# Hybrid decoder block on eight cores: spreading the cumulated decays by matmul into PSUM instead of by a broadcast load

## The chip, the cores and the metric

The kernel runs on the 8 cores of one Trainium2 chip. Every core runs the same program on its own inputs. The metric is the device time in microseconds of the slowest core. Before the change it is 882.32 us, the median of 3 runs (880.84 to 885.07).

## The reference

One layer, 2048 tokens, 1024 features, all in float32. A wide input projection feeds three causal mixers: a gated delta rule (4 heads of 128), a differential softmax attention with a distance penalty (4 heads), and a short gated convolution. Their outputs are gated, projected, merged and projected again. The change lies in the first mixer, whose part for each head and chunk is

```python
g = jnp.cumsum(to_chunks(g), axis=-1)                    # log decays, cumulated in the chunk
tril = jnp.tril(jnp.ones((GDN_CHUNK, GDN_CHUNK), bool))
strict = jnp.tril(jnp.ones((GDN_CHUNK, GDN_CHUNK), bool), k=-1)
decay = jnp.exp(jnp.where(tril, g[..., :, None] - g[..., None, :], -jnp.inf))
lower = jnp.where(strict, jnp.einsum('bhncd,bhnsd->bhncs', k_beta, k) * decay, 0.0)
```

followed by a triangular solve with `unit_lower = lower + I` and a scan over the chunks. The kernel uses chunks of 128 tokens, so there are 16 (TILES).

## The kernel before, in words

Each core computes 256 of the 2048 output rows (its own rows), but the keys and values of all tokens up to them, so the first half of the program is the same on every core. The order of the work on each engine is written out by hand, engine by engine, with semaphores between them. All matmuls of the projections split both operands in a high and a low part and take three products (mm3, lines 973 to 977). The stages, with their place on core 7 in the profiled execution:

- **Early blocks** (to about 105 us): x is loaded and split into xT_hi and xT_lo; the first two units of the projection are computed.
- **Full units** (to about 222 us): a unit is 128 columns of the projection, in four blocks of 512 tokens (full_block, line 984). A block is 24 matmuls of 512 columns. Units k and v are convolved by the DVE.
- **Tables** (between the units): the per-token decays g, their cumulated sums `tab["cum"]` and others, 64 columns each (16 chunks by 4 heads). `table_rows` (line 1894) copies the transposed cumulated sums into cum_rows_sb, and ScalarE stores them to HBM as cum_rows (line 1487).
- **Beats** (222 to about 423 us): the last 8 units (attention's keys K and values V) have 32 blocks, and each is one beat n, counted from 0. Beside the block of beat n each engine does a piece of the chunks, with c = n - GRAM_FROM = n - 2 for the newest chunk:
  - TensorE (lines 1059 to 1071): the full block; then four transposes of the keys kT(c) into bank 5 (L1068), then four gram products of the keys into bank 6 + c % 2 (L981), which first wait until the DVE's product of chunk c - 2 has freed that bank (C["low"]).
  - ScalarE (lines 1507 to 1528): copies the transposed keys to ktok_a(c), squares them four times into per-token sums, takes a logarithm; then the factors of chunk c - 1 and the four exponentials of dec(c - 1), exp(log_coef - dec), once GpSimd has added the mask. Then it rounds and stores the block's K or V.
  - GpSimd (lines 887 to 892): waits for the loaded dec(c), adds mask_lo to it in place (counted by C["cumM"]); then the low parts of the K block and of weights.
  - DVE (lines 1956 to 1979): log_coef of chunk c - 1, then chunk_low(c - 2): gram product times dec, in place in dec; then it evacuates block n (take_block). In beats 13 to 18 and 20 to 27 it also inverts the 32x32 diagonal blocks of chunks 0 to 7 and 8 to 15 (inverse_rows, small products and reductions, inv_prod and inv_Tt).
  - SP (lines 700 to 720): loads and stores, in this order within a beat.

The order on SP sets much of what follows, since each issue waits in turn:

```python
if rb == 0 and u + 1 < len(FULL):
    load_wide(WIDE.index(u + 1))        # w_full, 512 KB
if 0 < c + 1 < TILES:
    load_gram(c + 1)                    # kT(c+1); then dec(c+1), broadcast of cum_rows, 256 KB
if c == BATCH + 2:
    load_blocks(0)                      # four inv_L loads, c = 10, beat 12
if 0 <= c - 1 < TILES:
    store_ktok(c - 1)
if 0 <= c - 2 < TILES:
    store_low(c - 2)                    # low_all <- dec
```

kT(c + 1) waits for the gram products of chunk c - 1. Its buffers are two, those of dec four (DECS), those of ktok_a two. load_blocks(1) follows in beat 19, when all products are stored. The blocks of units from the fourth on go round five PSUM banks, 0 to 4 (BEAT_BANKS).

- **Own blocks, chunk scan, attention, merge** (from 423 us): the own rows' projection, the 16 steps of the scan with the inverses, attention and the output. This part loads cum_rows once more for the own chunks (line 765) and the change leaves it alone.

Of the kernel before, what the change touches and what calls it, by code (L numbers as in the profile page):

```python
# [21 lines left out]
F32 = mybir.dt.float32  # L22
# [64 lines left out]
BLOCKS = [(u, rb) for rb in range(RB) for u in range(2)] + [(u, rb) for u in range(2, len(FULL)) for rb in range(RB)]  # L87
BLOCK_AT = {ur: n for n, ur in enumerate(BLOCKS)}

EARLY_BANKS, BEAT_BANKS = 3, 5  # L90
AB_BANK = 3
UNIT_END = [BLOCK_AT[(u, RB - 1)] + 1 for u in range(len(FULL))]

# [96 lines left out]
def build(nc, x_pieces, x_own, consts_in, vecs_in, w_full, w_ab_in, w_own, alibi_in, a_log, dt_bias, lam_vecs,  # L190
          norm_post, w_branch, w_out, out):
    with ExitStack() as ctx:
# [6 lines left out]
        def need(e, s, n):  # L199

            if n > 0:
                e.wait_ge(s, n)
# [4 lines left out]
        class Room:  # L207
# [5 lines left out]
            def __call__(self, name, shape, dt=F32):  # L213
# [7 lines left out]


        keep = Room(BASE)
        consts = keep("consts", [P, 6, P])
        ident, ones, triu, mask_lo, mask_up, pair32 = [consts[:, n, :] for n in range(6)]
        vec = keep("vec", [P, VECS])
        diff_w = keep("diff_w", [P, 1])
        lam_s = keep("lam_s", [P, 4])
        neg_lam = keep("neg_lam", [P, 1])
        head_in = keep("head_in", [P, 2, H])  # L230
        tab = {n: keep("tab_" + n, [P, TILES * H]) for n in
               ("g", "cum", "ncum", "tot", "e_last", "k_decay", "lnb", "cumlnb", "ss", "lnss")}
        ab_exp = keep("ab_exp", [P, TILES, 2 * H])
        log_coef = keep("log_coef", [P, TILES, 2 * H])
        coef = keep("coef", [P, TILES, 2 * H])
        neg_coef = ab_exp[:, :, 0:H]
        GATE_AT = keep.at
# [3 lines left out]
        cum_rows_sb = keep("cum_rows_sb", [TILES * H, P])  # L241
        w_ab = keep("w_ab", [P, KT, 4 * H], F32R)
        w_ab_raw = keep("w_ab_raw", [P, KT, 2 * H])
        rs_own = keep("rs_own", [P, R])
        eps = vec[:, VEC_EPS:VEC_EPS + 1]

# [175 lines left out]
        def dram(name, shape):  # L422
            return nc.dram_tensor(name, shape, F32, kind="Internal").ap()
# [2 lines left out]
        k_parts = dram("k_parts", (2, H, P, SEQ))  # L426
        v_saved = dram("v_saved", (H, P, SEQ))
        cum_rows = dram("cum_rows", (TILES, H, P))
        low_all = dram("low_all", (TILES, H, P, P))

        diag = dram("diag", (TILES // BATCH, SUBS, BATCH, 2, H, SUB, SUB))
# [142 lines left out]
        def _(sp):  # L574
# [82 lines left out]
            def load_gram(c):  # L657

                need(sp, C["gram"], c - 1)
                if c == DECS // 2:  # L660
                    sp.wait_ge(conv_done, CONVS.index(LAST_SECOND) + 1)
                sp.dma_start(kT[c % 2][:, :, :], kv_saved[0:H, :, c * P:(c + 1) * P].rearrange("u p r -> p u r")
                             ).then_inc(kT_ld[c % 2], 16)
                need(sp, C["cumM"], c - 1)
                need(sp, low_st[c % 2], 16 * (c // 2 - 1))
                sp.dma_start(dec[c % DECS][:, :, :], cum_rows[c].partition_broadcast(P)).then_inc(cumB_ld[c % 2], 16)

            def store_ktok(c):
                sp.wait_ge(C["ktok"], c + 1)
# [25 lines left out]
            sp.wait_ge(tab_mm, 1)  # L695
            for u in KEYS_U:
                sp.wait_ge(stored[slot(u)], stored_after[u])
            sp.wait_ge(cum_stored, 16)
            load_gram(0)
            for n, (u, rb) in enumerate(BEATS):  # L700
                if rb == 0 and u + 1 < len(FULL):
# [152 lines left out]
        def _(pool):  # L854
# [30 lines left out]
            for g in range(2, WIDE.index(BEAT_UNIT) + 1):  # L885
                wide_low(g)
            for n, (u, rb) in enumerate(BEATS):
                c = n - GRAM_FROM
                if 0 <= c < TILES:

                    pool.wait_ge(cumB_ld[c % 2], 16 * (c // 2 + 1))
                    tt(dec[c % DECS][:, :, :], dec[c % DECS][:, :, :], per_head(mask_lo), ALU.add).then_inc(C["cumM"], 1)
                if n < K_BEATS:

                    part, high = raw[0][:, GDN_CONV - 1:][:, rb * R:(rb + 1) * R], stage[0][:, rb * R:(rb + 1) * R]
                    pool.wait_ge(staged, len(CONVS) + n + 1)
                    tt(part.bitcast(F32R), part, high, ALU.subtract).then_inc(k_low, 1)
                if rb == 1 and u + 1 < len(FULL):
                    wide_low(WIDE.index(u + 1))
# [72 lines left out]
        def _(pe):  # L972
# [64 lines left out]
            for u in range(2, BEAT_UNIT):  # L1037
# [16 lines left out]
                if u == AB + 4:  # L1054
                    pe.wait_ge(tab_v, 6)
                    pe.transpose(bank[7][0:n_tab, 2 * n_tab:2 * n_tab + P], tab["cum"][:, :], ident).then_inc(tab_mm, 1)

            pe.wait_ge(tab_v, 9)
            for n, (u, rb) in enumerate(BEATS):
                full_block(u, rb)  # L1060
                c = n - GRAM_FROM
                if 0 <= c < TILES:

                    pe.wait_ge(kT_ld[c % 2], 16 * (c // 2 + 1))
                    need(pe, C["ktok"], c)
                    need(pe, C["squares"], H * c)
                    for h in range(H):
                        last = pe.transpose(bank[5][:, h * P:(h + 1) * P], kT[c % 2][:, h, :], ident)  # L1068
                    last.then_inc(C["kT_turn"], 1)
                    need(pe, C["low"], c - 1)  # L1070
                    heads(bank[6 + c % 2], kT[c % 2], kT[c % 2]).then_inc(C["gram"], 1)
# [279 lines left out]
        def _(act):  # L1351
# [122 lines left out]
            for u in range(BEAT_UNIT):  # L1474
                if u == AB + 2:

                    act.wait_ge(tab_v, 2)
                    f(t_abs, ab_sum[:, :, :], ACT.Abs).then_inc(tab_a, 1)
                    exp_ln_set()
                    act.wait_ge(tab_a, 2)  # L1480
                    f(t_abs, t_abs, ACT.Exp, scale=-1.0).then_inc(tab_a, 1)
                    f(head_in[:, 0, :], head_in[:, 0, :], ACT.Exp).then_inc(tab_a, 1)
                    act.wait_ge(tab_a, 4)
                    f(t_abs, t_abs, ACT.Ln, bias=ones[:, 0:1]).then_inc(tab_a, 1)
                if u == AB + 5:
                    act.wait_ge(tab_v, 9)
                    act.dma_start(cum_rows.rearrange("c h r -> (c h) r"), cum_rows_sb[:, :]).then_inc(cum_stored, 16)
                full_unit(u)
                if u + 3 <= BEAT_UNIT + 1:
                    wide_high(u + 3)  # L1490
                if u == AB + 1:
                    act.wait_ge(tab_mm, 1)
                    f(ab_cols[:, :, :], bank[7][:, 0:TILES * 4 * H].rearrange("p (c e) -> p c e", e=4 * H), ACT.Copy
                      ).then_inc(tab_a, 1)
# [2 lines left out]
            act.wait_ge(tab_v, 8)  # L1497
            f(tab["e_last"][:, :], tab["tot"][:, :], ACT.Exp).then_inc(tab_a, 1)
            f(tab["k_decay"][:, :], tab["k_decay"][:, :], ACT.Exp).then_inc(tab_a, 1)

            def invert_turn(b):

# [4 lines left out]
            for n, (u, rb) in enumerate(BEATS):  # L1507
# [13 lines left out]
                if 0 <= c < TILES:  # L1521
                    act.wait_ge(C["logc"], c + 1)
                    f(coef[:, c, :], log_coef[:, c, :], ACT.Exp).then_inc(C["coef"], 1)
                    act.wait_ge(C["cumM"], c + 1)
                    for h in range(H):
                        last = f(dec[c % DECS][:, h, :], dec[c % DECS][:, h, :], ACT.Exp, scale=-1.0,
                                 bias=log_coef[:, c, h:h + 1])
                    last.then_inc(C["dec"], 1)
                if rb == 1 and BEAT_UNIT < u < len(FULL) - 1:
# [224 lines left out]
        def _(dve):  # L1754
# [139 lines left out]
            def table_rows():  # L1894
                n = TILES * H
                dve.wait_ge(tab_mm, 3)
                dve.tensor_copy(cum_rows_sb[:, :], bank[7][0:n, 2 * n:2 * n + P]).then_inc(tab_v, 1)

            tables = {(AB + 2, 2): table_sums, (AB + 3, 1): table_logs, (AB + 4, 1): table_cums, (AB + 5, 1): table_rows}
            for u in range(2, BEAT_UNIT):  # L1900
# [389 lines left out]
```

## Time and profile before

| | |
|---|---|
| median of 3 runs | 882.32 us (880.84 to 885.07) |
| profiled execution, its own time | 883.97 us |
| span of its slowest core (7) | 882.1 us |
| TensorE (PE) busy on it | 824.2 us, 93% |
| weight loads (PEld) | 720.2 us, 82% |
| DVE / ScalarE (ACT) / GpSimd (POOL) busy | 500.9 / 354.0 / 384.0 us |
| chain that ended last, by engine | PE 67%, DMA 12%, DVE 10%, SP's queue 4% |
| DMA | 145.7 MB, 165 GB/s in the mean |

The span is from the first to the last instruction of one core; the device time has about 2 us more around it. A busy TensorE says only that matmuls were in flight: they overlap, so the distance between the starts of two of them is what one costs. In the timeline, "[2.60 <-DMA kT<-kv_saved]" reads: the engine stood idle for 2.60 us, and what ended it was the landing of that DMA. SPq is the queue of SP that issues DMAs. Lines are those of the kernel before.

### The profile page before, as it was taken

What the parts mean: (1) busy time and instruction counts of PE and PEld (TensorE: products, weight loads), DVE (VectorE), ACT (ScalarE), POOL (GpSimd) and SP (SyncE); (2) the same over time, 40 slices, a digit from 0 to 9 for tenths busy, and PEclk for the clock granted to TensorE, in tenths of its full rate; (3) what the DMA queues carried; (4) which work ended last, traced back from release to release, by engine and by line L of the source; (5) the groups of instructions that cost most, each with busy time, mean ns of one, the idle gap of its engine ahead of it and who ended that gap; (6) DMA issues with size and microseconds to landing.
All of it is one profiled execution on the core that took longest, in us unless ns stands there. A gap on an engine that the chain in (4) does not pass through costs nothing.

```text
span 882.1 us, 13733 instructions; the slowest of 8 cores (866.5 to 882.1 us)
## 1 busy us (share of the span) xinstructions
PE 824.2 (93%) x5193; PEld 720.2 (82%) x5193; DVE 500.9 (57%) x936; ACT 354.0 (40%) x676; POOL 384.0 (44%) x226
## 2 busy tenths in 40 slices
PE   4999999999998979999999999999995899999887
PEld 2677888888887867878889999998994799989785
DVE  4883958566221289398723345546324756554792
ACT  5761213111565544201141434144324565656641
POOL 3781210220443433012367756666545666534740
PEclk9999999999999989999999999999997999999899
DMA  7421321124798976733796678666688676619931
GB/s 205 156 96 48 120 72 72 72 78 114 179 239 207 250 213 178 157 117 107 193 253 200 170 199 220 177 162 192 189 190 256 198 162 177 194 38 271 308 131 48
DMA packets 113905, 145.71 MB, mean 165 GB/s; under 512 B 32240, under 2 KB 80560, under 8 KB 110384
## 3 DMA queue, kind: packets, MB, share of 16 engines
q1 hardware_dynamic: 105120, 121.73, 50.6%
q10 hardware_dynamic: 8720, 23.11, 8.2%
q8 instruction: 42, 0.69, 0.4%
q14 instruction: 23, 0.19, 0.1%
HBM read 108.08 MB, written 36.73 MB: 164 GB/s over the span
## 4 chain that ended last, share of the span: by engine, by line
PE 67%; DMA 12%; DVE 10%; SPq 4%; issue 3%; ACT 2%; POOL 1%; DVEq 0%; ACTq 0%; POOLq 0%
PE bank L975 16%; PE bank L976 15%; PE bank L977 15%; PE bank L981 8%; DMA low_all<-dec 4%; DMA w_slot<-w_own 3%; PE bank L1222 2%; DVE inv_prod L1756 2%; PE bank L1257 2%; DMA Ts<-diag 2%; PE bank L1015 2%; PE bank L1243 2%; SPq L683 1%; DVE inv_Tt L1944 1%; DVE s_buf L1759 1%
## 5 line engine op out<-in xcount | busy, mean ns | idle before, releaser
L856 POOL TENSOR_TENSOR w_r<-w_slot,w_r 128x1024 fp32r<-128x1024 f32 x68 | 179.2, 2635 | 228.1 <-ACT w_r L1353 225.2
L975 PE MATMUL bank<-xT_hi,w_r 128*128 128x512 f32 x512 | 206.3, 403 | 14.0 <-DVE xT_lo L1759 11.2
L977 PE MATMUL bank<-xT_hi,w_r 128*128 128x512 f32 x512 | 201.7, 394 | 0.0
L976 PE MATMUL bank<-xT_lo,w_r 128*128 128x512 f32 x512 | 201.6, 394 | 0.0
L975 PE MATMUL bank<-xo_hi,w_r 128*128 128x256 f32 (+1 forms) x448 | 131.7, 294 | 12.3 <-POOL w_r L856 10.9
L1353 ACT ACTIVATE w_r<-w_slot 128x1024 fp32r<-128x1024 f32 (+1 forms) x74 | 74.7, 1029 | 168.7 <-DMA w_slot<-w_full 84.2
L975 PEld LDWEIGHTS bank<-xT_hi,w_r 128*128 128x128 f32 x512 | 97.8, 191 | 37.7 <-DVE xT_lo L1759 13.0
L976 PE MATMUL bank<-xo_lo,w_r 128*128 128x256 f32 (+1 forms) x448 | 126.6, 283 | 0.0
L977 PE MATMUL bank<-xo_hi,w_r 128*128 128x256 f32 (+1 forms) x448 | 126.3, 282 | 0.0
L977 PEld LDWEIGHTS bank<-xT_hi,w_r 128*128 128x128 f32 x512 | 97.4, 190 | 21.0
L976 PEld LDWEIGHTS bank<-xT_lo,w_r 128*128 128x128 f32 x512 | 97.7, 191 | 20.6 <-issue 1.0
L975 PEld LDWEIGHTS bank<-xo_hi,w_r 128*128 128x128 f32 x448 | 85.1, 190 | 15.0 <-POOL w_r L856 11.5
L976 PEld LDWEIGHTS bank<-xo_lo,w_r 128*128 128x128 f32 x448 | 85.2, 190 | 0.8 <-issue 0.5
L977 PEld LDWEIGHTS bank<-xo_hi,w_r 128*128 128x128 f32 x448 | 85.1, 190 | 0.0
L1759 DVE SCALAR_TENSOR_TENSOR stage<-raw,vec,stage 128x2048 f32<-128x2048 f32 x24 | 64.6, 2693 | 0.9
L856 POOL TENSOR_TENSOR raw<-raw,stage 128x512 fp32r<-128x512 f32 x16 | 17.8, 1114 | 83.9 <-ACT stage L1353 83.9
L2122 DVE CUSTOM_DVE_ANT_0 s_buf<-bank,alibi 128x512 f32<-128x512 f32 x64 | 40.0, 669 | 18.8 <-PE bank L1222 18.5
L856 POOL TENSOR_TENSOR pairM<-low,consts 128x512 f32<-128x512 f32 x16 | 20.5, 1284 | 69.0 <-DMA ktok<-ktok_all 69.0
L1756 DVE TENSOR_TENSOR state<-state_d,bank 128x512 f32<-128x512 f32 x15 | 10.3, 687 | 69.9 <-PE bank L981 69.9
L1756 DVE TENSOR_TENSOR inv_prod<-inv_Tt,inv_L 128x2 f32<-128x2 f32 (+45 forms) x122 | 45.1, 409 | 7.9 <-DMA inv_L<-low_all 7.8
L1756 DVE TENSOR_TENSOR raw<-bank,rs_pre 128x512 f32<-128x512 f32 x36 | 24.0, 686 | 42.6 <-PE bank L977 37.2
L856 POOL TENSOR_TENSOR wb_lo<-wb_raw,wb_hi 128x512 fp32r<-128x512 f32 x24 | 36.9, 1568 | 19.2 <-ACT wb_hi L1353 19.2
(214 smaller groups left out, 1498.2 us busy)
## 6 DMA issues: line engine op xcount, KB each, us to landing
w_slot<-w_own SPq DMA_DIRECT2D x56, 512.0 KB, 5.0
kv_saved<-stage ACTq DMA_DIRECT2D x8, 1024.0 KB, 3.9
k_in<-k_parts SPq DMA_DIRECT2D x8, 1024.0 KB, 12.1
w_slot<-w_full SPq DMA_DIRECT2D x14, 512.0 KB, 4.9
stage<-x_pieces SPq DMA_DIRECT2D x6, 1024.0 KB, 5.3
wb_raw<-w_branch SPq DMA_DIRECT2D x24, 256.0 KB, 6.0
kT<-kv_saved SPq DMA_DIRECT2D x16, 256.0 KB, 5.9
dec<-cum_rows SPq DMA_DIRECT2D x16, 256.0 KB, 6.1
```

The costliest lines, as they stand in the source:

```text
L856: return pool.tensor_tensor(out_, a, b, op)
L975: pe.matmul(dst, lhs[0], rhs[0], start=first, stop=False)
L976: pe.matmul(dst, lhs[0], rhs[1], start=False, stop=False)
L977: return pe.matmul(dst, lhs[1], rhs[0], start=False, stop=last)
L981: last = pe.matmul(dst[:, h * P:(h + 1) * P], lhs[:, h, :], rhs[:, h, :], start=True, stop=True)
L1015: last = pe.matmul(bank[AB_BANK + rb][0:4 * H, :], w_ab[:, k, :], x[:, k, rb * R:(rb + 1) * R], start=start, stop=stop)
L1222: last = pe.matmul(bank[n % SCORE_BANKS][:, 0:w], q_in[:, h, m, part, t * P:(t + 1) * P].bitcast(F32R), k_in[h % 2][:, m, g * R:g * R + w] ...
L1243: last = pe.transpose(dst[:, k * P:(k + 1) * P], s_buf[j % 2][:, 0, at:at + P], ident)
L1353: return act.activation(out_, in_, func, **kw)
L1756: return dve.tensor_tensor(out_, a, b, op)
L1759: return dve.scalar_tensor_tensor(out_, a, s, b, op0, op1)
L2122: dve.tensor_tensor_reduce(s_buf[p][:, m, g * R:g * R + w], bank[n % SCORE_BANKS][:, 0:w], alibi[:, t, g * R:g * R + w], 1.0, -3e38, ALU.a ...
```

## The change

Until now the cumulated decays of a chunk (4 heads by 128 values, one row) were brought to all 128 partitions by a load that repeats the row 128 times, and GpSimd added the mask. Now ScalarE reads both from a PSUM bank in which two matmuls have put their sum:

- The row is kept as a high and a low part (cum_hi, cum_lo, made by the DVE) and stored to HBM as cum_parts. SP loads two rows of 512 values into cum_row (two buffers) for each chunk.
- On TensorE, spread_cum(c - 1) stands behind the full block of the beat and ahead of the transposes: a matmul of a 2x128 block of ones with cum_row, and one of the identity with the mask, both 512 columns wide, in float32r, into bank 4 (CUM_BANK). It waits for the load and for the exponentials of the chunk before (C["dec"]), as there is one bank.
- The full blocks have four banks, 0 to 3, in place of five.
- C["cumM"] is counted by the second matmul. SP waits for it at the same place as before; SP's wait for low_st has moved to ScalarE, ahead of the exponentials.
- ScalarE makes rounded copies of the identity, the ones and the mask once, ahead of the beats.

```diff
-EARLY_BANKS, BEAT_BANKS = 3, 5
+EARLY_BANKS, BEAT_BANKS, CUM_BANK = 3, 4, 4
...
                 need(sp, C["cumM"], c - 1)
-                need(sp, low_st[c % 2], 16 * (c // 2 - 1))
-                sp.dma_start(dec[c % DECS][:, :, :], cum_rows[c].partition_broadcast(P)).then_inc(cumB_ld[c % 2], 16)
+                sp.dma_start(cum_row[c % 2][0:2, :], cum_parts[:, c].rearrange("t h r -> t (h r)")
+                             ).then_inc(cumB_ld[c % 2], 16)
...
-            sp.wait_ge(cum_stored, 16)
+            sp.wait_ge(cum_stored, 48)
...
             for n, (u, rb) in enumerate(BEATS):
-                c = n - GRAM_FROM
-                if 0 <= c < TILES:
-
-                    pool.wait_ge(cumB_ld[c % 2], 16 * (c // 2 + 1))
-                    tt(dec[c % DECS][:, :, :], dec[c % DECS][:, :, :], per_head(mask_lo), ALU.add).then_inc(C["cumM"], 1)
...
+            def spread_cum(c):
+
+                if c == 0:
+                    pe.wait_ge(tab_a, 10)
+                    pe.wait_ge(evac, BLOCK_AT[BEATS[0]])
+                pe.wait_ge(cumB_ld[c % 2], 16 * (c // 2 + 1))
+                need(pe, C["dec"], c)
+                pe.matmul(bank[CUM_BANK][:, :], ones_r[0:2, :], cum_row[c % 2][0:2, :].bitcast(F32R), start=True,
+                          stop=False)
+                pe.matmul(bank[CUM_BANK][:, :], ident_r[:, :], per_head(mask_r[:, :]), start=False, stop=True
+                          ).then_inc(C["cumM"], 1)
+
             pe.wait_ge(tab_v, 9)
             for n, (u, rb) in enumerate(BEATS):
                 full_block(u, rb)
                 c = n - GRAM_FROM
+                if 0 <= c - 1 < TILES:
+                    spread_cum(c - 1)
                 if 0 <= c < TILES:
...
-                    act.wait_ge(tab_v, 9)
+                    act.wait_ge(tab_v, 11)
                     act.dma_start(cum_rows.rearrange("c h r -> (c h) r"), cum_rows_sb[:, :]).then_inc(cum_stored, 16)
+                    for part, rows in enumerate((cum_hi, cum_lo)):
+                        act.dma_start(cum_parts[part].rearrange("c h r -> (c h) r"), rows[:, :].bitcast(F32)
+                                      ).then_inc(cum_stored, 16)
...
+            for rounded, at in ((ident_r, 0), (ones_r, 1), (mask_r, 3)):
+                f(rounded[:, :], consts[:, at, :], ACT.Copy).then_inc(tab_a, 1)
...
                     act.wait_ge(C["cumM"], c + 1)
+                    need(act, low_st[c % 2], 16 * (c // 2 - 1))
                     for h in range(H):
-                        last = f(dec[c % DECS][:, h, :], dec[c % DECS][:, h, :], ACT.Exp, scale=-1.0,
+                        last = f(dec[c % DECS][:, h, :], hp(bank[CUM_BANK])[:, h, :], ACT.Exp, scale=-1.0,
                                  bias=log_coef[:, c, h:h + 1])
...
+                dve.wait_ge(tab_v, 9)
+                dve.tensor_copy(cum_hi[:, :], cum_rows_sb[:, :]).then_inc(tab_v, 1)
+                dve.wait_ge(tab_v, 10)
+                tt(cum_lo[:, :], cum_rows_sb[:, :], cum_hi[:, :].bitcast(F32), ALU.subtract).then_inc(tab_v, 1)
```

The rest of the diff places the new tiles in memory. Two places show how the waits move. The first is SP's queue in beat 12, where the four inv_L loads stand; before:

```order
L577 DMA w_slot_75<-w_full 128x1024 [waits block_mm]
L662 DMA kT_102<-kv_saved 128x4x128 [waits c_gram]
L666 DMA dec_108<-cum_rows 128x512 [waits low_st1,c_cumM]
L683 DMA inv_L<-low_all 32x32x32 [waits low_st1,low_st0]
L683 DMA inv_L<-low_all 32x32x32 x3
L670 DMA ktok_all<-ktok_a_106 128x512 [waits c_ktok]
L674 DMA low_all<-dec_103 128x4x128 [waits c_low]
```

and with the change:

```order
L588 DMA w_slot_82<-w_full 128x1024 [waits block_mm]
L673 DMA kT_109<-kv_saved 128x4x128 [waits c_gram]
L676 DMA cum_row_80<-cum_parts 2x512 [waits c_cumM]
L694 DMA inv_L<-low_all 32x32x32 [waits low_st1,low_st0]
L694 DMA inv_L<-low_all 32x32x32 x3
L681 DMA ktok_all<-ktok_a_113 128x512 [waits c_ktok]
L685 DMA low_all<-dec_110 128x4x128 [waits c_low]
```

The order is the same; the third row no longer waits for a stored product, and its c_cumM is now counted by TensorE. The second place is TensorE at the end of a beat's full block, ahead of the transposes; before:

```order
L976 MATMUL bank<-xT_lo,w_r_87 128x512
L977 MATMUL bank<-xT_hi,w_r_85 128x512
L1068 MATMUL bank<-consts,kT_102 128x128 [waits c_squares,c_ktok,kT_ld1]
L1068 MATMUL bank<-consts,kT_102 128x128 x3
L981 MATMUL bank<-kT_102 128x128 x4
```

and with the change (the next beat, whose rows are the same but for the buffers):

```order
L982 MATMUL bank<-xT_lo,w_r_95 128x512
L983 MATMUL bank<-xT_hi,w_r_93 128x512
L1071 MATMUL bank<-cum_row_80,ones_r 128x512 [waits c_dec,cumB_ld1]
L1073 MATMUL bank<-mask_r,ident_r 128x512
L1088 MATMUL bank<-consts,kT_108 128x128 [waits c_squares,c_ktok,kT_ld0]
```

Two rows are new, and the first brings waits for a DMA (cumB_ld) and for ScalarE's exponentials (c_dec).

## Rows read from the trace of the kernel before

**Rows 1.** The cores: span and mean granted clock of three of eight.
```profile
core 3: 866.5 us, clock 0.991
...
core 5: 880.0 us, clock 0.983
...
core 7: 882.1 us, clock 0.982
```
**Rows 2.** TensorE timeline: start us, us, line, operation, count [idle <-releaser].
```profile
228.44 0.60 PE L1068 MATMUL bank<-consts,kT 128*128 128x128 f32 x4
...
230.01 0.39 PE L976 MATMUL bank<-xT_lo,w_r 128*128 128x512 f32 x1
...
235.00 0.39 PE L977 MATMUL bank<-xT_hi,w_r 128*128 128x512 f32 x1
...
235.23 0.60 PE L1068 MATMUL bank<-consts,kT 128*128 128x128 f32 x4
...
278.87 0.66 PE L1068 MATMUL bank<-consts,kT 128*128 128x128 f32 x4 [2.60 <-DMA kT<-kv_saved]
...
318.62 2.08 PE L981 MATMUL bank<-kT 128*128 128x128 f32 x8 [3.08 <-DVE dec L1756]
...
327.81 0.60 PE L1068 MATMUL bank<-consts,kT 128*128 128x128 f32 x4
...
379.80 0.50 PE L975 MATMUL bank<-xT_hi,w_r 128*128 128x512 f32 x1 [0.74 <-POOL w_r L856]
```
**Rows 3.** Windows: length, busy of PE, PEld, DVE, ACT, POOL, clock, DMA share, GB/s.
```profile
228.44:300.95 72.51, 69.91 (x361) 59.02 (x360) 16.48 (x39) 39.63 (x157) 31.37 (x24) 0.98 0.92 223
300.95:344.90 43.95, 37.76 (x181) 31.17 (x180) 35.61 (x124) 19.92 (x80) 14.06 (x11) 0.92 0.81 219
```
**Rows 4.** The chain of waits: start, duration in us, what.
```profile
272.28 8.28 DMA low_all<-dec
...
358.63 0.70 DVE dec L1756
```
**Rows 5.** SyncE's timeline: issues of DMAs.
```profile
265.29 0.50 SPq L662 DMA_DIRECT2D kT<-kv_saved  x1
...
299.04 7.58 SPq L683 DMA_DIRECT2D inv_L<-low_all  x4
...
362.64 5.38 SPq L683 DMA_DIRECT2D inv_L<-low_all  x3
```
**Rows 6.** The DVE's timeline, both inversions.
```profile
312.40 0.16 DVE L1756 TENSOR_TENSOR inv_prod<-inv_Tt,inv_L 128x1 f32<-128x1 f32 x1 [2.47 <-DMA inv_L<-low_all]
...
319.08 3.60 DVE L1756 TENSOR_TENSOR inv_prod<-inv_Tt,inv_L 128x91 f32<-128x91 f32 x2
...
325.56 0.45 DVE L1756 TENSOR_TENSOR inv_prod<-inv_Tt,inv_L 128x120 f32<-128x120 f32 x2
...
375.13 0.16 DVE L1756 TENSOR_TENSOR inv_prod<-inv_Tt,inv_L 128x1 f32<-128x1 f32 x1 [5.33 <-DMA inv_L<-low_all]
```
**Rows 7.** TensorE, line 1015: duration ns min/median/max, first and last start.
```profile
L1015 PE MATMUL bank<-xT_hi,w_ab x32: 387/394/398, 28.4 to 78.2; 128*16 128x512 f32 x32
```
**Rows 8.** DMA issues of the page: KB each, median us to landing.
```profile
dec<-cum_rows SPq DMA_DIRECT2D x16, 256.0 KB, 6.1
```
**Rows 9.** Groups: POOL and DVE in 312 to 359, DVE in 375 to 414.
```profile
L856 POOL TENSOR_TENSOR dec<-dec,consts 128x512 f32<-128x512 f32 x4 | 5.6, 1408 | 3.9 <-DMA dec<-cum_rows 3.9
...
L1756 DVE TENSOR_TENSOR inv_prod<-inv_Tt,inv_L 128x2 f32<-128x2 f32 (+45 forms) x61 | 24.6, 442 | 2.5 <-DMA inv_L<-low_all 2.5
...
L1756 DVE TENSOR_TENSOR inv_prod<-inv_Tt,inv_L 128x2 f32<-128x2 f32 (+45 forms) x61 | 20.5, 376 | 5.4 <-DMA inv_L<-low_all 5.3
```
**Rows 10.** ScalarE's timeline.
```profile
229.08 0.60 ACT L1353 ACTIVATE ktok_a<-bank 128x512 f32<-128x512 f32 x1 [1.94 <-PE bank L1068]
...
312.92 0.60 ACT L1353 ACTIVATE ktok_a<-bank 128x512 f32<-128x512 f32 x1 [7.37 <-DMA ktok_all<-ktok_a]
...
315.10 1.26 ACT L1353 ACTIVATE dec<-dec,log_coef 128x128 f32<-128x128 f32 x4
```

More of the change, by code:

```diff
@@ L223, in build @@
         keep = Room(BASE)
+        CONSTS_AT = keep.at
         consts = keep("consts", [P, 6, P])
+        ident_r, mask_r = [nc.alloc_sbuf_tensor_at(n, [P, P], F32R, offset=CONSTS_AT + at * P * 4)
+                           for n, at in (("ident_r", 2), ("mask_r", 3))]
         ident, ones, triu, mask_lo, mask_up, pair32 = [consts[:, n, :] for n in range(6)]
@@ L230, in build @@
         head_in = keep("head_in", [P, 2, H])
+        ones_r = nc.alloc_sbuf_tensor_at("ones_r", [P, P], F32R, offset=keep.at)
         tab = {n: keep("tab_" + n, [P, TILES * H]) for n in
-               ("g", "cum", "ncum", "tot", "e_last", "k_decay", "lnb", "cumlnb", "ss", "lnss")}
+               ("g", "tot", "cum", "ncum", "e_last", "k_decay", "lnb", "cumlnb", "ss", "lnss")}
         ab_exp = keep("ab_exp", [P, TILES, 2 * H])
+        PARTS_AT = keep.at
         log_coef = keep("log_coef", [P, TILES, 2 * H])
+        cum_hi = nc.alloc_sbuf_tensor_at("cum_hi", [TILES * H, P], F32R, offset=PARTS_AT)
+        cum_lo = nc.alloc_sbuf_tensor_at("cum_lo", [TILES * H, P], F32R, offset=PARTS_AT + P * 4)
         coef = keep("coef", [P, TILES, 2 * H])
@@ L243, in build @@
         w_ab_raw = keep("w_ab_raw", [P, KT, 2 * H])
+        assert keep.at <= GATE_AT + 2 * R * 4
+        keep.at = GATE_AT + 2 * R * 4
+        cum_row = [nc.alloc_sbuf_tensor_at(f"cum_row{n}", [P, R], F32, offset=GATE_AT + n * R * 4) for n in range(2)]
         rs_own = keep("rs_own", [P, R])
@@ L428, in build @@
         cum_rows = dram("cum_rows", (TILES, H, P))
+        cum_parts = dram("cum_parts", (2, TILES, H, P))
         low_all = dram("low_all", (TILES, H, P, P))
@@ L1499, in _ @@
             f(tab["k_decay"][:, :], tab["k_decay"][:, :], ACT.Exp).then_inc(tab_a, 1)
+            act.wait_ge(tab_a, 7)
+            act.wait_ge(tab_v, 11)
+            for rounded, at in ((ident_r, 0), (ones_r, 1), (mask_r, 3)):
+                f(rounded[:, :], consts[:, at, :], ACT.Copy).then_inc(tab_a, 1)
             def invert_turn(b):
```

## The prediction

> **What bounds the kernel now.** First the spans of the cores. The time is that of the slowest core: core 7 at 882.1 us, core 5 at 880.0, core 3 at 866.5 [rows 1]. The profiled execution took 883.97 us, 1.9 more than core 7's span and 1.65 more than the median of 882.32 us.
>
> Next the timeline of TensorE on core 7, in the stretch that the change touches. Write T(c) for the moment at which the full block ahead of chunk c's transposes is over; it is the block of beat c + 2. Inside a block 22 matmuls of 512 columns take 235.00 - 230.01 = 4.99 us, 0.227 us each; a beat (24 of them, four transposes, four gram products) takes 235.23 - 228.44 = 6.79 us [rows 2]. With nothing in the way T(15) would stand 15 beats or 102 us behind T(0). It stands 116.5 behind (344.90) [rows 2, 3]. So TensorE is the bound here, plus 14.5 us that something else costs. The same rows say where: T(0) to T(10) takes 72.5 us in place of 67.9, because at 278.87 it waited 2.60 us for the keys kT(7), and the rest of the 4.6 us follows it (granted clock 0.98 over these beats) [rows 2, 3]. T(10) to T(15) takes 43.95 in place of 34.0: at 318.62 a wait of 3.08 us for the DVE's product of chunk 10, then 9.2 us until T(13) at 327.81, though grams and block take 6.4 at full speed; the granted clock of the stretch is 0.92, a part of it spent at the level of 1.2 GHz in place of 2.4 [rows 2, 3].
>
> Then what stands behind the two waits. In the chain of waits the stretch is a string of low_all stores, such as 8.28 us at 272.28 [rows 4]: SP's issue of each dec load waits until a low_all store has landed, and everything else that SP issues stands behind it. SP issued kT(7) at 265.29, 13.5 us before it was there; by then the DMA engines were at a share of 0.92 from T(0) to T(10) [rows 3, 5]. The four inv_L loads go out from 299.04 and hold SP for 7.58 us; the DVE starts its first inversion at 312.40, having waited for them, 13.4 us behind the first issue [rows 5, 6]. From there to the last product at 358.63 the DVE is all but full, and TensorE waits for it. That product leads through a store, the second inv_L loads and a w_full load to a stall of 0.74 us at 379.80; behind this nothing holds the rest of the beats [rows 2, 4].
>
> **The change, part by part, on core 7.**
>
> 1. *Two matmuls per chunk, 16 times.* At 0.227 us each they put 0.45 us on every beat from T(1) on, 32 x 0.227 = 7.3 us in all. The first reads only two partitions; no row shows such a matmul. The nearest, the w_ab products with 16 columns of weights in place of 128, report 0.39 us, as the full ones do [rows 2, 7], so the 512 moving columns seem to set the length, and I take 0.227. Bounds: the two-partition matmul free (3.6 us in all), and 0.39, the reported length, if the new ones do not overlap with others (12.5 us). The Trainium skill, on the page TensorE: Matmul & The Clock Gate, section Back-to-back issue gap, gives about 131 ns for sustained matmuls of 512 columns; by it this term would be 4.2 us and the total 3.1 lower. The trace disagrees (227 ns), and the trace is taken.
>
> 2. *Sixteen loads of 256 KB become loads of 4 KB* (median 6.1 us to landing [rows 8]). At 223 GB/s over 7.25 us a beat moves 1.6 MB [rows 3], so some 15% of the traffic goes, and SP's wait for low_st goes to ScalarE, which asks for a store two beats older. kT(7) can then go out about 1.9 us after T(5), once the gram products of chunk 5 are done, and has over 12 us for its way with less in front of it. I take the whole loss of T(0) to T(10) as gone: -4.5 us. Bounds: 0 (the load is late anyway) and -4.5.
>
>    T(10) is then 228.44 + 6.79 + 9 x 7.25 = 300.5 against 300.95: -0.4.
>
> 3. *SP now waits for TensorE.* The count cumM came from GpSimd, beats ahead; now it comes when the spread behind the full block is done. At each beat SP is held until T(c) + 0.5, and behind it stand the ktok store, the low store, the next kT load, and in beat 12, behind T(10), the four inv_L loads. Their first issue moves from 299.04 to 300.5 + 1.1 = 301.6: +2.6. In the second inversion, with less traffic ahead, the DVE began 375.13 - 362.64 = 12.5 us behind the first issue, not 13.4 [rows 5, 6]; I take 12.5, the lighter case. The inversion then starts at 314.1, +1.7, and so does the gram product that stands at 318.62, at 320.4. Bounds: +0.8 (if landing gains 1.8) and +2.6.
>
> 4. *GpSimd's addition goes.* Sixteen in all, four of them between 312 and 359, 5.6 us [rows 9]. There they hold up the DVE: a pair of inversion products took 3.60 us at 319.08, a wider pair 0.45 at 325.56 [rows 6]. The price is in the two inversions: 61 groups of the same products cost 24.6 us in the first, with these additions, and 20.5 in the second, without [rows 9]. So up to -4.1 us. It is worth only what TensorE waits for: from 320.4 the slow block stays (9.2 us, T(13) = 329.6), then two beats of 7.25 in place of the 17.1 that stood there with two DVE waits. T(15) = 344.1 against 344.90: -0.8. The last product comes about 0.5 earlier than 358.63.
>
> 5. *Beats 18 and on.* Two further spreads behind T(15), +0.9, so TensorE arrives at 379.2 where it arrived at 379.06; the w_full chain lets it go on at 379.3, against 379.80. Net -0.5 us; there the gain of 4 pays for the last matmuls.
>
> 6. *Small things.* Three copies of 128x128 on ScalarE, each at most the 0.60 us of a 128x512 copy, two small DMAs and two DVE operations: hidden, since ScalarE waited 1.94 us for TensorE's first transposes [rows 10]; without that cover 2 us. Four banks instead of five for blocks: a block's evacuation is one beat behind, four would do. The exponentials read PSUM now, four in 1.26 us as they stand [rows 10]; they are off the path wherever ScalarE waits for TensorE, and the new wait for low_st is met by then. Each at nothing.
>
> Sum: -0.5, so 883.97 - 0.5 = 883.5 on the profiled execution's scale and 881.8 on the median's; I say 882. Other cores with fewer waits pay more (a core without a late kT pays up to +4 at T(10)), but it has up to 15 us in hand; core 5, paying 7.3 in full, would be at 887.3.
>
> **Rivals.**
>
> *A, faster: the four inv_L issues are slow only because the queues are full.* For it: their 7.58 us fall into the heaviest traffic. If they took 4 x 0.5 us, what the kT issue took at 265.29, SP would be free 5.6 us sooner, the DVE would start about 309, the wait at T(12) and its slow clock would go, and T(15) would be 228.44 + 6.79 + 14 x 7.25 = 336.7 plus what the DVE still costs, some 2: -6, so 876. The Trainium skill, on the page DMA: Bandwidth & Descriptors, section Issuing engines are not separate DMA queues, calls the sequencer's time for starting a DMA usually small beside the DMA; by that rule this rival wins. Against: the second set of four, issued when the beats' loads were over, still held SP for 5.38 us in the first three alone [rows 5]. Chance 0.22.
>
> *B, slower: ScalarE's chain takes the DVE's place.* ScalarE sat 7.37 us, until 312.92, on the landing of a ktok store [rows 10]. That store is issued behind the inv_L loads: at 299.04 + 7.58 = 306.6 now, at about 309.2 in the changed kernel, landed 315.5 if it takes 6.3 us again. The exponentials of chunk 10 end 3.5 us later, 319.0, and TensorE's spread of chunk 11 now waits for them, since there is one bank. That is 1 us inside the DVE's wait (320.4 less the transposes). It decides from a landing of about 7.3 us on; with the 8.28 that a store took at 272.28 [rows 4] and the slower clock behind a longer stall it costs 2 to 4 us there, and the ktok store of every other beat, now issued only behind T(c), has some 7 us before ScalarE waits and 10 before TensorE does. Two or three such misses and the sum is +6: 888. Chance 0.20.
>
> *C, slower: the matmuls are paid in full and nothing is relieved*, since the loads were hidden or kT is late through others: +7.3 on 882.32, so 890. Against: the chain runs through the very wait that goes [rows 4]. Chance 0.08.
>
> **How the numbers follow.** The forecast has 0.50. About 0.5% (4.4 us) is what a measurement of this kernel can tell from no change. Faster is A, 0.22; slower is B and C, 0.28; same is the forecast, 0.50. The range goes from A's 876 to C's 890, since leaving either side out would leave out over 0.2; the likeliest case alone, with its bounds (kT not relieved +4.5, landing and DVE relief 1 to 2 either way), spans 879 to 887.
>
> **What would show it.** Beats of 7.25 us from T(1) to T(10) with no wait for kT; SP's cum_row issues right behind each spread; inv_L first issued near T(10) + 1; the DVE's products of the first inversion near 20.5 us in sum; the longest wait of TensorE in the stretch still at gram 12, now 4 to 5 us, for the DVE. Wrong if T(12) passes without a stall (A), if TensorE's spread waits for ScalarE in several beats (B), or if beats are 7.25 and the old waits stand (C).

## The result, and the profile after

The changed kernel takes 891.15 us (median of the runs beside which the kernel before took 880.84): the ratio is 1.0103, 95% interval [1.0066, 1.0141]. It is slower by about 9 us, where 882 with no change was forecast and 876 to 890 was the range. The profiled execution took 888.93 us; the one before took 883.97 [rows 1]. Some executions, in which the cores of a die were slowed together, are left out of the ratio.

The longest and the shortest span in the profiled execution after, and that of core 7:

```profile
core 0: 887.1 us, clock 0.984
...
core 5: 878.4 us, clock 0.989
...
core 7: 879.6 us, clock 0.990
```

Another core is now the slowest, and which one it is changes from run to run, so every comparison below is made core by core, or between means over the eight cores. The mean span of the eight cores was 874.3 us before and is 882.8 now, in one profiled execution each; such a mean scatters by about 1.2 us from one execution of a kernel to the next, and the 874.3 turns out to be a quick one (see experiment 4).

**Where the time went.** T(c) is the prediction's: the moment at which the full block ahead of chunk c's transposes is over. It is read on each core's timeline of TensorE and averaged over the eight cores, for the two kernels and for the four experiments that follow (us, one profiled execution per row, so differences of 1 us say little):

| kernel | T(0) | T(0) to T(10) | T(10) to T(15) | T(15) | T(15) to the end | mean span |
|---|---|---|---|---|---|---|
| before | 227.5 | 70.6 | 45.2 | 343.3 | 531.0 | 874.3 |
| after | 233.2 | 75.8 | 41.6 | 350.6 | 532.2 | 882.8 |
| after, five banks | 228.5 | 75.8 | 41.1 | 345.4 | 533.3 | 878.7 |
| before, four banks | 233.6 | 70.0 | 45.7 | 349.3 | 532.7 | 882.0 |
| after, 128-row spread | 233.0 | 72.1 | 41.6 | 346.7 | 532.7 | 879.4 |
| after, both repairs | 227.7 | 72.1 | 42.3 | 342.1 | 533.4 | 875.5 |

Two columns got longer: what lies ahead of T(0), by 5.7 us, where the forecast had put nothing; and the ten beats, by 5.2 us. One got shorter, T(10) to T(15), by 3.6 us. On core 7 alone T(0) to T(10) was 72.5 and is 75.8.

**Ahead of T(0): a stall of 3.30 us at 105 us.** TensorE's timeline on core 7 after (columns: start, us, engine and line, operands, idle time ahead of it and what ended it), then the DVE's in the same stretch:

```profile
100.00 0.39 PE L983 MATMUL bank<-xT_hi,w_r 128*128 128x512 f32 x1
100.32 1.16 PE L1051 MATMUL bank<-consts,x_sq 16*128 16x16 f32 x16
104.78 0.76 PE L981 MATMUL bank<-xT_hi,w_r 128*128 128x512 f32 x1 [3.30 <-DVE raw L1784]
105.34 0.63 PE L982 MATMUL bank<-xT_lo,w_r 128*128 128x512 f32 x1
105.77 0.63 PE L983 MATMUL bank<-xT_hi,w_r 128*128 128x512 f32 x1
...
107.78 0.39 PE L982 MATMUL bank<-xT_lo,w_r 128*128 128x512 f32 x1
```

```profile
93.77 9.28 DVE L1787 SCALAR_TENSOR_TENSOR stage<-raw,vec,stage 128x2048 f32<-128x2048 f32 x3
...
103.34 1.89 DVE L1784 TENSOR_TENSOR raw<-bank,rs_pre 128x512 f32<-128x512 f32 x3
```

Read it from the DVE's side. Until 103 us it is busy with a convolution over 2048 columns. So all four blocks of the third unit, 8 to 11, are still in PSUM, one in each of the banks 0 to 3, and their evacuations begin at 103.34. Block 12, the first of the fourth unit, is also the first one whose bank comes from the rotation that the change shortened, and with four banks it is given bank 0, where block 9 still lies. TensorE waits for that, 3.30 us, then starts at 1.2 GHz: the matmuls follow one another at 0.43 us, and come back to 0.227 behind 107.47. Those before the stall are at 2.4 GHz. The cores differ in how long the slow level lasts, from 6 matmuls on core 7 to 14 on cores 0 and 6; the wait itself is 3.28 to 3.30 us on all eight. The windows of 14 us over this place show granted clocks of 0.88 on core 7 and 0.76 on core 0. The same DVE work is just as late in the kernel before (its evacuations begin at 104.43 on core 7), but there block 12 goes into bank 4, which is free, and TensorE goes on at once. TensorE and the DVE of core 7 before:

```profile
101.41 1.16 PE L1045 MATMUL bank<-consts,x_sq 16*128 16x16 f32 x16
102.50 0.50 PE L975 MATMUL bank<-xT_hi,w_r 128*128 128x512 f32 x1
...
104.43 1.89 DVE L1756 TENSOR_TENSOR raw<-bank,rs_pre 128x512 f32<-128x512 f32 x3
```

**The beats: 7.65 us, not 7.25.** TensorE on core 7 after, around the spread of chunk 0, and its weight loads (PEld) in the same place:

```profile
238.56 0.39 PE L983 MATMUL bank<-xT_hi,w_r 128*128 128x512 f32 x1
238.88 0.50 PE L1071 MATMUL bank<-cum_row,ones_r 2*128 2x512 f32 x1
239.30 0.50 PE L1073 MATMUL bank<-mask_r,ident_r 128*128 128x512 f32 x1
239.64 0.60 PE L1088 MATMUL bank<-consts,kT 128*128 128x128 f32 x4
```

```profile
238.34 0.19 PEld L983 LDWEIGHTS bank<-xT_hi,w_r 128*128 128x128 f32 x1
238.88 0.18 PEld L1071 LDWEIGHTS bank<-cum_row,ones_r 2*128 2x128 f32 x1 [0.35 <-issue]
239.30 0.19 PEld L1073 LDWEIGHTS bank<-mask_r,ident_r 128*128 128x128 f32 x1 [0.25 <-issue]
```

From the start of the block's last matmul to the transposes it is 239.64 - 238.56 = 1.08 us. Without the spread it would be one matmul's 0.227, so the spread costs 0.85 us. Look at the spacings: 0.32 us into the two-row matmul, 0.42 from it to the next, 0.34 from that to the transposes. And look at the weight loads: inside a block each starts well ahead of its matmul (238.34, for the matmul at 238.56), but the two of the spread start only with their matmuls, behind 0.35 and 0.25 us of waiting for nothing but the issue.

**The stretch of the inversion.** SP, ScalarE and TensorE of core 7 after, T(10) standing at 307.77:

```profile
308.73 0.24 SPq L676 DMA_DIRECT2D cum_row<-cum_parts  x1
309.08 4.36 SPq L694 DMA_DIRECT2D inv_L<-low_all  x4
313.49 0.64 SPq L681 DMA_DIRECT2D ktok_all<-ktok_a  x1
```

```profile
320.27 0.60 ACT L1373 ACTIVATE ktok_a<-bank 128x512 f32<-128x512 f32 x1 [7.28 <-DMA ktok_all<-ktok_a]
...
322.44 1.12 ACT L1373 ACTIVATE dec<-bank,log_coef 128x128 f32<-128x128 f32 x4
```

```profile
323.71 0.47 PE L1071 MATMUL bank<-cum_row,ones_r 2*128 2x512 f32 x1 [0.56 <-ACT dec L1373]
...
324.89 1.06 PE L987 MATMUL bank<-kT 128*128 128x128 f32 x8
...
333.65 1.16 PE L987 MATMUL bank<-kT 128*128 128x128 f32 x8 [0.95 <-DVE dec L1784]
```

These answer to the rows of [rows 2, 5, 10]. The spread at T(12) waits for ScalarE's exponentials, which stand behind ScalarE's wait for the ktok store, which SP issued behind the four inv_L loads. On core 7 that is 0.56 us. Over the cores it is 0.56 to 2.72, the most on core 0, where the row is:

```profile
328.04 0.47 PE L1071 MATMUL bank<-cum_row,ones_r 2*128 2x512 f32 x1 [2.72 <-ACT dec L1373]
```

A stop at T(12) is not new in itself: in the kernel before, the transposes there waited on six of the eight cores, by 0.4 to 3.7 us, mostly for kT. What has all but gone are the waits of the gram products for the DVE: at chunks 12 to 14 they came to 6.0 us before (mean over the cores) and to 0.8 after. On core 7 the gram product of chunk 12, at 318.62 before with 3.08 us of waiting, now follows at 324.89 with none, since the DVE's product of chunk 10, begun at 323.67, is over by then. What is left there is the 0.95 us ahead of 333.65.

The DVE's products of the first inversion (core 7, groups, 308 to 360 us: instructions, busy us, mean ns, idle before):

```profile
L1784 DVE TENSOR_TENSOR inv_prod<-inv_Tt,inv_L 128x2 f32<-128x2 f32 (+45 forms) x61 | 21.2, 388 | 0.6 <-DMA inv_L<-low_all 0.6
```

That was 24.6 us [rows 9]. The windows of core 7, T(0) to T(10) and T(10) to T(15), which answer to [rows 3]:

```profile
core 7: us, PE busy (x) PEld busy (x) DVE busy (x) ACT busy (x) POOL busy (x), PEclk, DMA share, GB/s
...
231.99:307.77 75.78, 75.78 (x379) 60.59 (x378) 15.51 (x39) 38.29 (x157) 18.51 (x14) 1.00 0.63 191
307.77:347.89 40.12, 38.62 (x191) 30.55 (x191) 32.32 (x124) 19.18 (x80) 6.95 (x5) 1.00 0.71 193
```

TensorE has a matmul in flight in every one of the 75.78 us: no wait for kT is left, on this core or any other, and the DMA share went from 0.92 to 0.63.

### The profile page after: what moved, and what is told of

Read it like the earlier page. It is cut to its first block, busy times and chain, and to the rows that moved or that the text cites. A ratio compares the mean times of both kernels' runs of the same rounds, so it can differ in the third digit from the quotient of the medians.

```text
span 887.1 us, 13806 instructions; the slowest of 8 cores (878.4 to 887.1 us)
## 1 busy us (share of the span) xinstructions
PE 834.6 (94%) x5225; PEld 723.9 (82%) x5225; DVE 500.3 (56%) x938; ACT 352.2 (40%) x679; POOL 364.3 (41%) x210
## 4 chain that ended last, share of the span: by engine, by line
PE 76%; DVE 9%; DMA 7%; ACT 2%; SPq 2%; issue 2%; POOL 1%; DVEq 0%; ACTq 0%
PE bank L981 18%; PE bank L982 17%; PE bank L983 17%; PE bank L987 10%; DMA w_slot<-w_own 3%; PE bank L1242 2%; PE bank L1277 2%; DMA gate_in<-gates 2%; DVE xT_lo L1787 2%; DVE stage L1787 2%; PE bank L1263 2%; PE bank L1021 1%; DVE s_buf L1787 1%; PE bank L1195 1%; PE bank L1219 1%
## 5 line engine op out<-in xcount | busy, mean ns | idle before, releaser
L981 PEld LDWEIGHTS bank<-xT_hi,w_r 128*128 128x128 f32 x512 | 97.3, 190 | 40.1 <-DVE xT_lo L1787 13.8
L981 PEld LDWEIGHTS bank<-xo_hi,w_r 128*128 128x128 f32 x448 | 86.0, 192 | 14.6 <-POOL w_r L867 11.9
L983 PEld LDWEIGHTS bank<-xo_hi,w_r 128*128 128x128 f32 x448 | 86.1, 192 | 0.0
L1787 DVE SCALAR_TENSOR_TENSOR stage<-raw,vec,stage 128x2048 f32<-128x2048 f32 x24 | 66.6, 2776 | 0.9
L2154 DVE CUSTOM_DVE_ANT_0 s_buf<-bank,alibi 128x512 f32<-128x512 f32 x64 | 40.1, 669 | 19.2 <-PE bank L1242 18.9
L1784 DVE TENSOR_TENSOR state<-state_d,bank 128x512 f32<-128x512 f32 x15 | 10.3, 687 | 69.9 <-PE bank L987 69.9
L1784 DVE TENSOR_TENSOR raw<-bank,rs_pre 128x512 f32<-128x512 f32 x36 | 23.9, 685 | 43.1 <-PE bank L983 41.6
L1787 DVE SCALAR_TENSOR_TENSOR xT_lo<-stage,vec,xT_hi 128x512 fp32r<-128x512 f32 x32 | 44.5, 1447 | 2.9 <-ACT xT_hi L1373 2.9
L1784 DVE TENSOR_TENSOR inv_prod<-inv_Tt,inv_L 128x2 f32<-128x2 f32 (+45 forms) x122 | 41.8, 382 | 7.0 <-DMA inv_L<-low_all 7.0
```

The costliest lines, as they stand in the source:

```text
L981: pe.matmul(dst, lhs[0], rhs[0], start=first, stop=False)
L983: return pe.matmul(dst, lhs[1], rhs[0], start=False, stop=last)
L1784: return dve.tensor_tensor(out_, a, b, op)
L1787: return dve.scalar_tensor_tensor(out_, a, s, b, op0, op1)
L2154: dve.tensor_tensor_reduce(s_buf[p][:, m, g * R:g * R + w], bank[n % SCORE_BANKS][:, 0:w], alibi[:, t, g * R:g * R + w], 1.0, -3e38, ALU.a ...
```

## The experiments

Four kernels ran, one after the other on one chip and beside the same 31 runs of the kernel before (885.43 us there, 4.6 above the first series; the ratios allow for that, times of the two series are not to be compared). They form a square: each of the two losses is taken away alone and both together, and the first is also put into the kernel before.

**1. Five banks until the beats begin.** The fifth bank belongs to the spread only from beat 0 on; ahead of it the rotation may have five.

```
-    return (n - 2 * RB) % BEAT_BANKS
+    return (n - 2 * RB) % (BEAT_BANKS if n >= BLOCK_AT[BEATS[0]] else BEAT_BANKS + 1)
```

> The changed kernel with five rotating banks for the blocks ahead of the beats, and four only from beat 0 on (where the fifth bank belongs to the spread). Theory: the stall of 3.28 us that TensorE has at about 105 us on every core, and the 1.2 GHz clock for some 14 matmuls behind it, come from the fourth-bank rotation alone. Then that stall is gone, T(0) comes 5 to 6 us sooner than in the changed kernel (about 228 in place of 233), and the time is about 885 against 891. Rival: the stall is a wait for the DVE's evacuation that would come in any rotation (the DVE is late for another reason), and with five banks it only moves to a later block; then T(0) and the time stay.

Measured: 889.21 us, ratio to the kernel before 1.0047 [1.0019, 1.0074] where the unrepaired change had 1.0103. The stall is gone: on core 7 the block's first matmul follows at once behind the norm products.

```profile
102.45 1.17 PE L1051 MATMUL bank<-consts,x_sq 16*128 16x16 f32 x16
103.54 0.50 PE L981 MATMUL bank<-xT_hi,w_r 128*128 128x512 f32 x1
```

Mean T(0) is 4.8 us sooner, the beats are as before the repair (75.8), and nothing moved to a later block. The ratio drops by 0.0056, 4.9 us; as the two ratios come from different series, that is known to about 4 us either way. T(0) came where the expectation had it. The 885 us didn't, since this series runs slower as a whole. The stall belongs to the rotation.

**2. Four banks in the kernel before.** The opposite test: one number changed there, `BEAT_BANKS` from 5 to 4.

```
-EARLY_BANKS, BEAT_BANKS = 3, 5
+EARLY_BANKS, BEAT_BANKS = 3, 4
```

> The kernel before with four rotating banks in place of five and nothing else changed. Theory: the bank count alone makes the stall, so it appears here too, 3.3 us at about 99 to 105 us, with the slow clock behind it, T(0) comes 5 to 6 us later than in the kernel before, and the time is 887 against 881.5. Rival: the stall needs something else of the change (the moved buffers, the extra stores); then nothing differs from the kernel before by over 1 us.

Measured: 890.60 us, ratio 1.0054 [1.0034, 1.0073], so 4.8 us more. TensorE of core 7:

```profile
105.81 0.77 PE L975 MATMUL bank<-xT_hi,w_r 128*128 128x512 f32 x1 [3.29 <-DVE raw L1756]
106.37 0.63 PE L976 MATMUL bank<-xT_lo,w_r 128*128 128x512 f32 x1
```

The same 3.29 us in the same place, and mean T(0) 6.1 us later. It takes nothing else of the change to lose this time, and the expectation's rival, the moved buffers and extra stores, is out. That the time lost (4.8) is less than what T(0) lost (6.1) is within what single profiled executions can tell.

**3. The first spread matmul over 128 rows.** ScalarE fills the row buffers with zeros once, ahead of the beats (SP's first load waits for it), so all 128 rows can be read: rows 2 to 127 add nothing.

```
+                if u == AB + 5:
+                    act.wait_ge(cum_stored, 48)
+                    for n in range(2):
+                        f(cum_row[n][:, :].bitcast(F32R).rearrange("p (h c) -> p h c", h=H), per_head(ident), ACT.Copy, scale=0.0
+                          ).then_inc(cum_stored, 1)
...
-                pe.matmul(bank[CUM_BANK][:, :], ones_r[0:2, :], cum_row[c % 2][0:2, :].bitcast(F32R), start=True,
+                pe.matmul(bank[CUM_BANK][:, :], ones_r[:, :], cum_row[c % 2][:, :].bitcast(F32R), start=True,
```

> The changed kernel with the first spread matmul over all 128 partitions (the row buffers hold zeros in the other 126, written once ahead of the beats; the sums are the same). Theory S: the spread costs 0.85 us a beat and not 0.45 because its two-partition operand between 128-partition ones makes the weight loads and matmuls follow one another in place of overlapping; then a beat from T(1) to T(10) takes 7.25 us in place of 7.65, T(10) comes 3.6 us sooner, and the time is 5 to 6 us below the changed kernel's. Rival: the cost is in the switch between banks, in the wait for the spread's semaphores or in the streamed mask operand that repeats by a zero stride; then the beat stays at 7.65.

Measured: 888.22 us, ratio 1.0037 [1.0009, 1.0064]. T(0) to T(10) is 72.0 to 72.1 us on every core, which is the prediction's 6.79 + 9 x 7.25 = 72.04. TensorE of core 7:

```profile
240.55 0.39 PE L983 MATMUL bank<-xT_hi,w_r 128*128 128x512 f32 x1
240.78 0.39 PE L1071 MATMUL bank<-cum_row,ones_r 128*128 128x512 f32 x1
241.00 0.39 PE L1073 MATMUL bank<-mask_r,ident_r 128*128 128x512 f32 x1
241.23 0.60 PE L1088 MATMUL bank<-consts,kT 128*128 128x128 f32 x4
```

From 240.55 to 241.23 it is 0.68 us, three times 0.227: both spread matmuls now flow like any other. The mask operand with its zero stride costs nothing extra, and neither does the bank. Reading 126 rows of zeros makes the matmul cheaper: all of the 0.40 us went with the two-row form.

**4. Both repairs.**

> The five banks of the first run and the 128-partition spread of the third together. If both causes are right they add: T(0) at 228, beats of 7.25, T(10) at about 300.5 and a time within 0.5% of the kernel before, 879 to 883, which is what the blind forecast said. If only the banks were right, about 885.

Measured: 882.84 us, ratio 0.9959 [0.9933, 0.9985]: slightly faster than the kernel before, by about 3.6 us. T(0) is back (227.7), the beats take 72.1, and the two repairs add up within the intervals: 1.0103 - 0.0056 - 0.0066 = 0.9981 would be their separate sum, against 0.9959. Both repaired places look as in 1 and 3. The weight loads of core 7 show how the cost disappeared:

```profile
240.59 0.19 PEld L983 LDWEIGHTS bank<-xT_hi,w_r 128*128 128x128 f32 x1
240.82 0.19 PEld L1071 LDWEIGHTS bank<-cum_row,ones_r 128*128 128x128 f32 x1
241.04 0.19 PEld L1073 LDWEIGHTS bank<-mask_r,ident_r 128*128 128x128 f32 x1
```

The load for the spread's first matmul, which starts at 241.04, stands at 240.82, ahead of it again, with no idle time named.

The runs of this series can also be compared directly, by the span averaged over the eight cores and over all executions that the ratios use: 876.6 us for the kernel before (29 executions), 880.0 for run 1 (10), 881.5 for run 2 (9), 880.6 for run 3 (10) and 874.3 for run 4 (10). Taking the bank away costs 4.9 us in the kernel before (run 2) and 6.3 in the changed one (run 3 against run 4); the two-row form costs 5.8 (run 1 against run 4), where 16 x 0.40 us would be 6.4. With both repairs the gain is 2.3 us. The profiled execution of the kernel before, at 874.3, was thus some 2 us quicker than that kernel's mean.

What this run doesn't gain back stands at T(12), where the spread waits for ScalarE by 0.9 to 3.8 us on the eight cores. TensorE of core 0:

```profile
316.70 0.47 PE L1071 MATMUL bank<-cum_row,ones_r 128*128 128x512 f32 x1 [1.44 <-ACT dec L1373]
```

There too it ends with exponentials behind a ktok store that SP issued behind the inv_L loads. The same wait takes up to 4.2 us in run 3, and up to 2.72 in the changed kernel.

**Not run.** Four further experiments have no result: the ktok store issued ahead of the inv_L loads (it would test the chain just shown), the broadcast load kept without the addition, load and addition both kept (the two would price the forecast's terms 2 and 4 apart), and the spread as one matmul in place of two. What they would have told is left open below.

## Why the prediction was wrong, step by step

**Item 6 is the step that failed outright: a term put at nothing cost about 5 us.** It said: "Four banks instead of five for blocks: a block's evacuation is one beat behind, four would do." That was read off the beats, and there it holds. But the same constant sets the rotation of the blocks ahead of the beats, from block 12 on, and there four blocks wait in PSUM while the DVE convolves. Runs 1 and 2 show it from both sides: 4.9 us gained by giving the bank back, 4.8 lost by taking it from the kernel before. Of the forecast's rows only the w_ab group came from before 228 us, and none was read for banks, although its own account of the kernel says that units from the fourth on use the rotation. The stretch that "the change touches" was taken to be the stretch where the new instructions stand, and not every place where the changed constant is read.

**Item 1: the term was mis-sized, and this cost as much.** The two matmuls were put at 0.45 us a beat; they take 0.85. The upper bound (12.5 us in all, from 0.39 each) didn't hold it either: 16 x 0.85 = 13.6 us, 6.3 more than the 7.3 in the sum. The argument, that the moving columns set the length, is right for 128-row matmuls, as run 3 shows exactly. The row that it leaned on, for the w_ab products [rows 7], has fewer weight columns but all 128 rows. The Trainium skill, on the page TensorE: Matmul & The Clock Gate, section LDWEIGHTS (loading the stationary operand), says that a weight load over few rows takes as long as one over 128; the trace agrees on the load itself (0.18 against 0.19 us), and what the two-row form loses is that the load no longer runs ahead of its matmul. The 131 ns per matmul that the Trainium skill gives on the same page, section Back-to-back issue gap, weighed in item 1, would have made the miss larger.

**Item 2 held on core 7.** On every core all waits for kT between T(0) and T(12) are gone. In the kernel before, ten beats took 68.1 us on the two cores without such waits and up to 75.3 on core 5. The sum for ten beats was right to 0.1 us once the matmuls flow (72.1). But by mean over the cores the relief was only 70.6 - 68.1 = 2.5 us, not core 7's 4.5: the forecast took one of the worst cores for the kernel. So even with the repaired spread the ten beats are 1.5 us longer in the mean (72.1 against 70.6), and it is the stretch behind them, 2.9 us shorter in run 4, that pays for it. Core 5, which the forecast let pay its 7.3 us in full, was the core with the most to get back. Here the share of the load alone wasn't tested apart from the addition.

**Item 3 held in its mechanism, and its price was too high.** SP's issues stand where they were forecast, the cum_row issue right behind the spread and inv_L next, first issued 1.3 us behind T(10). But the four issues took 4.36 us on core 7 (3.23 to 4.52 over the eight cores), not 7.58, and the DVE began its first inversion at 318.10, 9.0 us behind the first issue where 12.5 had been taken. Counted from T(10), that is 10.3 us in place of the forecast's 13.6, and these 3.3 us are nearly all of what the stretch came out shorter by (see below). So the sign that the forecast named, a wait of 4 to 5 us for the DVE at gram 12 as the longest of the stretch, did not come: there is none at gram 12 on core 7, and 0.95 at gram 13. Rival A said this would happen in lighter traffic; it did by half (it wanted 4 x 0.5 us). The second set of four still held SP for 4.8 to 6.0 us.

**Item 4 mostly held.** The products took 21.2 us against 24.6, and 20.5 were forecast. One attribution in it was wrong by half. The pair of 3.60 us at 319.08 [rows 6] was put down to the additions, but GpSimd first did a weight subtraction there and then the addition, and the pair's two products took 2.35 us beside the one and 1.32 beside the other:

```profile
318.95 2.37 POOL L856 TENSOR_TENSOR w_r<-w_slot,w_r 128x1024 fp32r<-128x1024 f32 x1
321.27 1.30 POOL L856 TENSOR_TENSOR dec<-dec,consts 128x512 f32<-128x512 f32 x1
```

A pair of 3.23 us is still there after, on core 7 at 325.48, beside the weight subtraction. The rows of the two engines in the changed kernel:

```profile
326.18 2.41 POOL L867 TENSOR_TENSOR w_r<-w_slot,w_r 128x1024 fp32r<-128x1024 f32 x1
```

```profile
325.48 3.23 DVE L1784 TENSOR_TENSOR inv_prod<-inv_Tt,inv_L 128x98 f32<-128x98 f32 x2
```

Over the eight cores, 52 of the inversions' small operations (products and reductions) took more than 1 us before, 25 of them beside an addition and no weight subtraction; after, it is 26, all beside one of GpSimd's subtractions. All 78 ended 0.04 to 0.41 us behind a GpSimd operation.

T(10) to T(15) took 40.1 us on core 7, where the forecast had 43.6 (344.1 - 300.5). The clock, at 0.92 over that stretch before, is 1.00. So the miss of T(15) on core 7 divides as follows: 344.1 was forecast, 3.55 come from the later T(0) and 3.7 from the dearer beats, 3.5 are gained in this stretch, and the sum, 347.85, is where it stands (347.89).

**Item 5.** The stall behind the w_full chain that core 7 had at 379.80 [rows 2] is gone, as forecast. T(15) to the end is longer by 1.2 us in the mean; two spreads of 0.85 would be 1.7.

**The rivals.** Rival B's mechanism is there, on the chain that it named, but once per run and for 0.56 to 2.72 us, where B wanted several such misses. A's quick issues are there by half. C, the matmuls paid in full with nothing relieved, comes nearest in its number (890) and is wrong in its reason, so its number is luck: the relief came, and two other costs ate it. The chance for slower came true through a mechanism that no rival held. With both repairs the time is 0.4% below the kernel before's, inside the 0.5% that the forecast called no change. That it agrees so well is in part luck too: the DVE's stall at gram 12, which the sum held, did not come, and the relief in the beats was that of one core.

**What stays open.** How the gain of T(10) to T(15), 3.6 us in the mean, divides between the load and the addition is not shown; nor is it whether SP's order makes the wait at T(12). The time after T(15) is 2.4 us longer with both repairs than before, more than two spreads of 0.45 explain; but it is 1.7 longer in run 2, which has no spread, and the profiled execution of the kernel before was a quick one, so scatter between executions is the likely reason.

## What to carry to other kernels

When a change takes a buffer from a rotation, look at every place in the program that the rotation serves, the early ones too, and find in each how far behind its consumer is: a resource is enough or not at its worst moment, not at the place of the edit. Don't price a matmul with a short contraction by the shape of its moving operand alone; look at whether its weight load still starts ahead of it, and try padding with zeros, which here made the matmul cheaper. And a forecast made on one slowest core should be redone on the cores that don't have its waits, since they pay the added work and get nothing back.

## What the runs showed of the hardware

- A two-row matmul of 512 columns between 128-row ones costs itself and its neighbours 0.85 us for two in place of 0.45, and its weight load and the next one start only with their matmuls (behind 0.35 and 0.25 us without work). Over 128 rows with zeros the cost is gone, at 0.227 us each. Whether the switch or the small count does it isn't separated by these runs.
- A stall of TensorE of 3.3 us moved T(0) by 4.8 to 6.1 us in the mean over the cores: behind it the matmuls came at 0.43 us apiece for a while, the level of 1.2 GHz, for 6 matmuls on core 7 and 14 on core 0.
- Some small operations of the DVE end only when the GpSimd operation beside them does: a product took 2.35 us beside a weight subtraction of 2.37, another 1.32 beside an addition of 1.30, where a pair of a wider form took 0.45. All 78 operations of the inversions over 1 us, in both kernels and on all cores, ended 0.04 to 0.41 us behind such a GpSimd operation. Many others overlap one and stay short, and no run here takes the subtraction away, so this rests on the overlap alone.
